# A schedule step between the norm's logarithm and its exponential on ScalarE, in three of four retention heads

### What is the reference?

```python
qf = rotary(q.reshape(bsz, s, RET_HEADS, RET_DK), pos)
kf = rotary(k.reshape(bsz, s, RET_HEADS, RET_DK), pos) * (RET_DK ** -0.5)
vf = v.reshape(bsz, s, RET_HEADS, RET_DV)
yr = retention(qf, kf, vf)                      # (q k^T * decay) v, per head
yr = yr * lax.rsqrt(jnp.mean(yr * yr, axis=-1, keepdims=True) + EPS)
yr = silu(g_ret) * yr.reshape(bsz, s, RET_V)
o_ret = yr @ ret_out
```

### What was edited?

On all three engines, `ret_do` of heads 0, 1 and 2 gets one more step. On ACT it stands between the logarithm (`Ln`) and the exponential (`Exp`) of the norm; the wait for the logarithm's end now names that instruction and comes after the step. On DVE it stands between the product with the gate and the product with the root, and on PE at the end of the head. `upper` and `lower`, which come behind, move one step on as well. Nothing that is computed changes.

```diff
--- before.py
+++ after.py
@@ -2568,6 +2568,12 @@
         yield
 
 
+def apart(h):
+
+    for _ in range(1 if h < 3 else 0):
+        yield
+
+
 def two_lines(first, then, after, least):
 
     done = [0, 0]
@@ -2656,6 +2662,7 @@
         yield
         yield
         yield
+        yield from apart(h)
 
     def gates(gn):
         for i in range(2):
@@ -2803,7 +2810,7 @@
     a.wait_ge(*K.after(f"{st} nT6"))
     a.wait_ge(*K.const_landed(st + "_c"))
 
-    def rstd(o, name, ready, later):
+    def rstd(o, name, ready, later, between=()):
         a.wait_ge(*K.after(ready))
         a.activation(o.SQ, o.Y, ACT.Square).then_inc(*S.up(f"{st} sq{name}"))
         for _ in range(later):
@@ -2811,7 +2818,9 @@
         a.wait_ge(*K.after(f"{st} ss{name}"))
         a.activation(o.RS, K.banks[f"{st} ss{name}"][:, 0:256], ACT.Ln, bias=K.par("eps6"), scale=1.0 / 512).then_inc(
             *S.up(f"{st} ss{name} read"))
-        own()
+        log = S.now()
+        yield from between
+        a.wait_ge(*log)
         a.activation(o.RS, o.RS, ACT.Exp, scale=-0.5).then_inc(*S.up(f"{st} rs{name}"))
 
     def upper(o, g, name):
@@ -2856,7 +2865,7 @@
                 a.wait_ge(*K.after(f"{st} rend{h - 1}"))
             a.activation(r_.Y[:, j:j + 2, :], half2(K.banks[f"{st} pv{h}{j}"]), ACT.Copy).then_inc(
                 *S.up(f"{st} pv{h}{j} read"))
-        yield from rstd(r_, f"r{h}", f"{st} pv{h}2 read", 5 if h == 3 else 3)
+        yield from rstd(r_, f"r{h}", f"{st} pv{h}2 read", 5 if h == 3 else 3, apart(h))
         yield
         yield
         upper(r_, h, f"ry{h}")
@@ -3060,9 +3069,11 @@
         yield from late(h)
         v.wait_ge(*K.after(f"{st} g{h}2 read"))
         v.tensor_tensor(r_.Y, r_.Y, SG, MUL).then_inc(*S.up())
-        yield
-        yield
-        own()
+        gated = S.now()
+        yield
+        yield
+        yield from apart(h)
+        v.wait_ge(*gated)
         v.wait_ge(*K.after(f"{st} rsr{h}"))
         v.scalar_tensor_tensor(out=r_.Y, in0=r_.Y, scalar=0.5, in1=r_.RS.unsqueeze(1).broadcast_to([128, 4, 256]),
                                op0=MUL, op1=MUL).then_inc(*S.up(f"{st} ry{h}"))
```

### What did one profiled run look like?

How to read it: one execution, slowest core, us unless ns; L and a number is a source line. 1 busy time by engine, 2 the same in 40 slices (tenths; PEclk the granted TensorE clock), 3 DMA queues, 4 the chain that set the end, 5 groups by cost and what they waited for, 6 DMA issues and landing times.

```text
span 2671.0 us, 37475 instructions
## 1 busy us (share of the span) xinstructions
PE 2299.3 (86%) x16398; PEld 1740.1 (65%) x16398; DVE 1262.8 (47%) x1918; ACT 935.0 (35%) x1366; POOL 2.5 (0%) x8
## 2 busy tenths in 40 slices
PE   8988766666889866766799999999999999999998
PEld 6775212111565311211499999989989999888997
DVE  2684222211584111110355478765555557866554
ACT  3233100000124000000355468654445546764543
POOL 0000000000000000000000000000000000000000
PEclk9999988888999888788999999999999999999999
DMA  7105999999618999999844444354444345335452
GB/s 281 64 1 241 428 427 428 428 427 427 295 41 339 417 427 428 427 428 428 336 160 152 144 182 158 127 199 177 179 170 176 140 162 190 127 127 190 158 190 103
DMA packets 47818, 663.18 MB, mean 248 GB/s; under 512 B 5280, under 2 KB 5536, under 8 KB 7584
## 3 DMA queue, kind: packets, MB, share of 16 engines
q1 hardware_dynamic: 47072, 657.39, 61.2%
q0 software_dynamic: 576, 3.32, 0.3%
HBM read 659.64 MB, written 1.05 MB: 247 GB/s over the span
## 4 chain that ended last, share of the span: by engine, by line
PE 55%; DMA 28%; DVE 8%; ACT 7%; issue 2%; DVEq 0%; SPq 0%; ACTq 0%
DMA ring<-w_dram 27%; PE ps L2427 7%; PE ps L2429 7%; PE ps L2428 7%; PE ps L1887 3%; PE ps L818 3%; PE ps L2680 2%; PE ps L2681 2%; PE ps L2682 2%; PE ps L850 2%; PE ps L1252 2%; ACT r L2404 2%; PE ps L3280 1%; PE ps L3281 1%; PE ps L3282 1%
## 5 line engine op out<-in xcount | busy, mean ns | idle before, releaser
L2415 DVE TENSOR_TENSOR r<-ring,r 128x1024 fp32r<-128x1024 f32 (+1 forms) x392 | 505.1, 1301 | 346.0 <-ACT r L2404 345.4
L2427 PE MATMUL ps<-r 128*128 128x256 f32 x2112 | 608.0, 288 | 15.5 <-DVE arena L3014 5.7
L2428 PE MATMUL ps<-r 128*128 128x256 f32 x2112 | 598.2, 283 | 0.0
L2429 PE MATMUL ps<-r 128*128 128x256 f32 x2112 | 598.0, 283 | 0.0
L2404 ACT ACTIVATE r<-ring 128x1024 fp32r<-128x1024 f32 (+1 forms) x392 | 429.4, 1116 | 269.0 <-PE ps L2429 131.6
L818 PE MATMUL ps<-ring 128*32 128x512 f32 x1952 | 303.1, 753 | 197.2 <-DMA ring<-w_dram 197.2
L2427 PEld LDWEIGHTS ps<-r 128*128 128x128 f32 x2112 | 405.5, 192 | 23.0 <-issue 7.0
L2428 PEld LDWEIGHTS ps<-r 128*128 128x128 f32 x2112 | 405.8, 192 | 0.2
L2429 PEld LDWEIGHTS ps<-r 128*128 128x128 f32 x2112 | 405.5, 192 | 0.0
L818 PEld LDWEIGHTS ps<-ring 128*32 128x32 f32 x1952 | 61.8, 123 | 423.1 <-DMA ring<-w_dram 214.0
L1033 DVE TENSOR_TENSOR arena<-ps,arena 128x512 f32<-128x512 f32 x16 | 11.1, 692 | 458.3 <-PE ps L818 458.3
(11 more groups left out here) (429 smaller groups left out, 3318.9 us busy)
## 6 DMA issues: line engine op xcount, KB each, us to landing
ring<-w_dram SPq DMA_DIRECT2D x303, 2048.0 KB, 23.6
arena<-w_dram SPq DMA_DIRECT2D x6, 2048.0 KB, 11.0
ring<-w_dram SPq DMA_DIRECT2D x4, 1024.0 KB, 4.9
cst<-w_dram POOLq DMA_DIRECT2D x2, 973.0 KB, 6.1
x<-x_dram SPq DMA_DIRECT2D x1, 1024.0 KB, 6.1
ring<-w_dram SPq DMA_DIRECT2D x2, 512.0 KB, 12.7
out_dram<-x SPq DMA_DIRECT2D x4, 256.0 KB, 2.0
ring<-w_dram SPq DMA_DIRECT2D x1, 768.0 KB, 14.8
```

The costliest lines, as they stand in the source:

```text
L2415: v.tensor_tensor(lo, w, hi.bitcast(F32), SUB).then_inc(*S.up(f"lo {s}", *(["free " + name] if last else [])))
L2427: pe.matmul(out, hi[:, k, :], K.HH[:, k, :], start=k == 0, stop=False)
L2428: pe.matmul(out, hi[:, k, :], K.HL[:, k, :], start=False, stop=False)
L2429: r = pe.matmul(out, lo[:, k, :], K.HH[:, k, :], start=False, stop=k == 7)
```

### How fast was the old version?

| | |
|---|---|
| time, median of 3 (lowest, highest) | 2670.84 us (2669.44, 2673.55) |
| profiled execution, its own time | 2672.82 us |
| its span | 2671.0 us |
| PE busy | 2299.3 us, 86% |
| DVE busy | 1262.8 us, 47% |
| ACT busy | 935.0 us, 35% |
| hyb0, 1335 to 1520 us: PE, DVE, ACT busy of 185.00 us | 182.76, 105.85, 96.69 us |
| hyb1, 1895 to 2100 us: PE, DVE, ACT busy of 205.00 us | 200.55, 111.42, 97.00 us |

### What was predicted before the run?

PE was taken to bound the kernel where the change acts; ending six stalls of 0.75 us, with nothing given back, gave 2670.8 - 4.5 = 2666.3 us. The prediction was 2666.4 us, range 2662.8 to 2670.8.

### Faster or slower?

New time over old: 0.9977, so close to no change.

The changed kernel takes 2666.84 us (median of 13 runs, 2662.17 to 2670.82), and the kernel before, run beside it, 2672.23 us (13 runs, 2669.44 to 2675.03). The ratio is 0.9977, with a 95% interval from 0.9969 to 0.9984: 0.23% less time, about 6 us by the ratio and 5.4 us by the medians.

A forecast was written before the change was run, and what follows sets the result against it.

The forecast's parts named there:

- What bounds the kernel there: Heads 0 to 2, both hybrid stages: PE nearly full, only one stall a head left, six waits, 4.5 us in all.
- The chain behind the stall: ACT's two 1.28 us table loads delay copies, then DVE, then PE by 0.75 us; first copy would start 1.62 us sooner.
- Nothing given back: Exponential ends 2 us later, third tile cut where before, DVE's root product doesn't wait, table loads unchanged; no time lost.
- The size of one stall: PE's wait for a tile's lower part, one per head in heads 0 to 2: 0.75 us each, 4.5 us for six.
- The way to the other side: Later exponential, gating and split delay next head's first tiles, 1.5 us in six heads: 2675.4 us; slower by over 0.2%: 0.06.

### Why was the prediction right, and where it missed?

The main cause of the 0.23% is that in heads 0 to 2 of both hybrid stages ScalarE copies the upper parts of two weight tiles before it does the exponential with its table load, and not behind both, and so ends one stall of TensorE a head, six in all, each worth 0.97 us. With the exponential back behind the logarithm and all else of the change kept, the time was 2673.02 us, ratio 1.0 (0.9991 to 1.0008), and TensorE's waits for the lower parts were 4.7 us again; with ScalarE's new order alone it was 2667.66 us, ratio 0.998 (0.997 to 0.999), and the waits were down to 0.2 us, which the changed kernel has too.

- **What bounds the kernel there: right.** TensorE was taken as nearly full, with one stall a head as all that a change of order could win. It was busy for 182.76 of 185.00 us in the first stage's heads before, and for 185.00 of 185.00 us after. In the second stage's stretch it went from 200.55 to 202.03 of 205.00 us.
- **The chain behind the stall: right.** Logarithm and exponential, each with a table load of 1.28 us, held ScalarE; VectorE waited 6.20 us for the next upper part; TensorE waited for VectorE's lower part. The forecast was that the copy would start 1.62 us sooner, and it started 1.74 us sooner; the lower part was ready about 1 us ahead of TensorE's need, forecast 0.9 us. The queue's order is what matters: the copies needed nothing that the exponential makes, and stood behind it only in the program. The Trainium skill, "PSUM — Partial Sum Buffer", section "Engine vs sequencer instructions", has the queues of ScalarE and VectorE as strictly first in, first out; the trace agrees, since the copy came right behind the exponential at 1380.39 us, without a gap.
- **Nothing given back: right.** The exponential was to end 2 us later and ended 1.89 us later; the third tile's copy starts at 1382.29 us on the old clock in both kernels; no new wait of TensorE shows in the heads. The added step on VectorE was thought to keep the root's product from waiting. It did, but wasn't needed: with VectorE left as it was, its product waited 0.39 us and TensorE lost nothing.
- **The size of one stall: the term that was mis-sized.** The sum took 6 x 0.75 = 4.5 us, from the idle time in the profile's row. A stall cost 0.97 us: heads went from 39.82 to 38.85 us, and the starts of the matmuls around it were 0.98 us further apart than the usual 0.12 us each. The row counts from the end of the matmul ahead, and a matmul's record lasts 0.28 us while the next one starts 0.12 us after its start: 0.16 us of the delay are left out. The matmul behind the stall also started its successor late, after 0.19 us and not 0.12. With 0.75 + 0.16 + 0.07 = 0.98 us the two ways of counting agree. So the sum is 6 x 0.97 = 5.8 us, or 0.22%, and not 4.5 us, or 0.17%. The forecast gave a gain of over 0.2% a chance of 0.22, and a time within 0.2% 0.72; the measured 0.23% lies on the side that was given the lower chance, with an interval, 0.16% to 0.31%, that holds the bound. The Trainium skill, "Perfetto Trace Analysis", section "Tensor Engine Instruction (MATMUL, LD_WEIGHTS)", says that a matmul's end is estimated from its size, not observed. No run here shows where a matmul really ended; starts are what the price above was taken from.
- **The nearness of the time: in part luck.** The forecast was 2666.4 us and the measured time 2666.84. The forecast started from 2670.8 us, the median of three runs, and over 13 runs the kernel before took 2672.23 us. The base was thus 1.4 us too low and the gain 1.3 us too small, and the two cancel; from 2670.8 us the right price of a stall would have given 2665.0 us.
- **The way to the other side: did not come.** The later exponential, gating and split could have held back the next head's first tiles, at 1.5 us a head; heads 0 to 2 are 0.97 us shorter each, head 3 isn't longer for it, and no new wait shows. (What the forecast put down for this way, 2675.4 us, is 2675.3 by its own terms.)

Two rivals fell. That the later steps on VectorE and TensorE, or the later upper and lower parts, brought the gain is refuted by the run that kept them and put the exponential back behind the logarithm: 2673.02 us, the time of the kernel before. That the block of two table loads and the wait between logarithm and exponential hurt by being in one piece is refuted by the run that moved both together one step later: 2666.06 us, ratio 0.9977 (0.9967 to 0.9987), and a stretch of 1036.49 us against the changed kernel's 1036.50.

### What carries over to other kernels?

On an engine that works its queue in order, ask of each long item off the critical path what short item behind it feeds the critical engine, and put that one ahead: here two copies of 1 us, put ahead of a table load and an exponential in each of six heads, ended six stalls, and it didn't matter whether the pair was split or moved. Take the price of a TensorE stall from start to start of the matmuls around it, or from the period of the loop with and without it, not from the idle time in the wait's row. When the effect is as small as the spread of the start of a stage, measure between two marks inside the region that changed, head by head, beside the timed runs.

### What did the runs show that was not expected?

**The granted clock between the stages.** In the run with ScalarE's part alone, and in the one with the change in head 0 alone, 10 us at the start of the feed-forward stage after hyb0 were granted a mean clock of 0.83, between the levels of 1.2 and 2.4 GHz, and the stretch from hyb0's last square to hyb1's first was 1.3 to 1.4 us longer; in the changed kernel and the kernel before it was 1.00. Windows of the run with ScalarE's part alone (us, then busy us of PE, of PE's weight loads, of DVE, ACT and POOL, then PE's granted clock, DMA share and GB/s):

```profile
1780.00:1790.00 10.00, 7.88 (x50) 7.27 (x51) 6.77 (x14) 7.77 (x17) 0.53 (x1) 0.83 0.30 101
1779.00:1784.90 5.90, 3.66 (x24) 2.56 (x22) 2.87 (x8) 5.29 (x15) 0.53 (x1) 1.00 0.43 139
```

and of the run with logarithm and exponential together one step later:

```profile
1780.00:1790.00 10.00, 7.72 (x58) 6.68 (x57) 7.28 (x15) 9.10 (x20) 0.53 (x1) 1.00 0.30 101
1779.70:1785.60 5.90, 3.66 (x24) 2.57 (x22) 2.88 (x8) 5.30 (x15) 0.53 (x1) 1.00 0.43 137
```

The second line of each is the stretch up to the stage's first projection matmul. TensorE did the same in both, 24 matmuls and 3.66 us busy of 5.90, and only one lost the clock right behind it. There the starts of the matmuls were 0.21 us apart, as in these rows of the timeline of PE, and 0.12 us in the other run:

```profile
1785.77 0.41 PE L2428 MATMUL ps<-r 128*128 128x256 f32 x1
1785.98 0.41 PE L2429 MATMUL ps<-r 128*128 128x256 f32 x1
```

The first 18 matmuls took 3.60 us from first start to last, against 2.17 us in the other run. These 1.4 us are the whole excess between the stages. What decides which execution loses the clock stays open; no run was made for it. It explains most of what the two whole stretches had too much, 1.3 and 1.8 us, while every head came out as forecast.

**Two table loads for logarithm and exponential.** The Trainium skill, "ScalarE: Activation LUTs", section "Table sets: the hidden batching unit", has a set that holds both functions, so that a logarithm and then an exponential take one load. The traces differ: all 16 norms of the hybrid stages have a load of 1283 ns before each of the two, in the kernel before and in the changed one, and the measurement decides. A step between the two neither added nor saved a load.
